# Feature-major input and result, pre-tiled weights, and norm statistics spread among the matmuls of a two-layer trunk

### Which function is being tuned?

```python
def rmsnorm(x, w):
    xf = x.astype(jnp.float32)
    y = xf * lax.rsqrt(jnp.mean(xf * xf, axis=-1, keepdims=True) + NORM_EPS)
    return (y * w.astype(jnp.float32)).astype(x.dtype)
...
def sq_relu_mlp(h, w_up, w_down):
    return jnp.square(jax.nn.relu(h @ w_up)) @ w_down
...
    for layer in range(DEPTH):          # DEPTH = 2
        h = rmsnorm(x, norm_w[layer, 0])
        if layer % 2 == 0:
            proj = h @ w_in_even[j]     # 1024 x 3096
...                                     # gated linear attention, forgetting attention
            mix = jnp.concatenate([out_a, out_b], axis=-1) @ w_out_even[j]
        else:
            proj = h @ w_in_odd[j]      # 1024 x 2560
...                                     # chunked attention, RG-LRU
            mix = jnp.concatenate([out_c, out_d], axis=-1) @ w_out_odd[j]
        x = x + rmsnorm(mix, norm_w[layer, 1])
        h = rmsnorm(x, norm_w[layer, 2])
        x = x + rmsnorm(sq_relu_mlp(h, w_mlp_up[layer], w_mlp_down[layer]), norm_w[layer, 3])
```

### What was edited?

The host hands x over with features on partitions and takes the result in that layout, so the transposes and copies at both ends are gone; x goes straight into `xT`, and the result is stored from `xT` by halves of a block. The weights come as 47 tiles whose rows are contiguous, and five of them are cast directly into SBUF, so that the first projections use no `wsb`. There are four square buffers `sqt`. In the output projection and the MLP the sums of squares stand singly between groups of eight matmuls, and the post-norm's inverse root of an MLP block is formed in the up phase of the next. The next layer's first norm is computed inside the MLP of layer 0 for the first three blocks, and inside the chunked attention for the fourth.

```diff
+    PRE = [(0, 0, 0), (0, 0, 1), (0, 0, 2), (0, 0, 3), (0, 2, 0), (0, 2, 1), (0, 2, 2), (1, 0, 0), (0, 2, 3), (1, 0, 1),
+           (1, 0, 2), (1, 0, 3), (1, 2, 0), (1, 2, 1), (1, 2, 2), (1, 2, 3)]
...
 
-        xT = sb("xT", [128, 8, T], F32)
...
-                ncols = PIECES[piece][1]
-                e.wait_ge(s_cv[piece % 4], 16 * (piece // 4 + 1))
-                e.dma_start(out=wbuf[k % 3][:, :, 0:ncols],
-                            in_=wsb[piece][:, 0:8 * ncols].rearrange("p (k n) -> p k n", k=8)).then_inc(s_wl[k % 3], 16)
-
...
+                e.wait_ge(s_cv[piece % 4], 16 * ((piece - FIRST_CONVERTED) // 4 + 1))
+                e.dma_start(out=wbuf[k % 3][:, :, :], in_=wsb[piece].rearrange("p (k n) -> p k n", k=8)).then_inc(s_wl[k % 3], 16)
+
+            for i in range(4):
+                e.dma_start(out=xT[:, 0, 2 * i:2 * i + 2, :], in_=x_d[:, 0, 2 * i:2 * i + 2, :]).then_inc(s_x0[i], 16)
...
-            for tt in range(NT):
-                if tt >= 6:
-                    e.wait_ge(s_tp, 2 * (tt - 6) + 2)
-                e.dma_start(out=xs[tt % 6], in_=x_d[tok(tt), :]).then_inc(s_xs[tt % 6], 16)
-
...
+            for n in range(1, NB):
+                e.dma_start(out=xT[:, n, :, :], in_=x_d[:, n, :, :]).then_inc(s_x[n], 16)
...
-            for tt in range(NT):
-                e.wait_ge(s_oa, tt + 1)
-                e.wait_ge(s_ov, tt + 1)
-                e.dma_start(out=out_d[tok(tt), :], in_=ys[tt % 6]).then_inc(s_os[tt % 6], 16)
-            for i in range(6):
-                e.wait_ge(s_os[i], 16 * (3 if i < 4 else 2))
+            for n in range(NB):
+                for hf in range(2):
+                    e.wait_ge(s_res, 24 + 2 * n + hf + 1)
+                    e.dma_start(out=out_d[:, n, 4 * hf:4 * hf + 4, :], in_=xT[:, n, 4 * hf:4 * hf + 4, :]).then_inc(s_os, 16)
...
-            def convert(i):
-                src, ncols = PIECES[i]
-                if i >= 4:
-                    e.wait_ge(s_cv[i % 4], 16 * (i // 4))
-                e.dma_start(out=wsb[i][:, 0:8 * ncols].rearrange("p (k n) -> p k n", k=8),
-                            in_=src.rearrange("(k p) n -> p k n", p=128)).then_inc(s_cv[i % 4], 16)
+            def convert(piece):
+                j = piece - FIRST_CONVERTED
+                if j >= 4:
+                    e.wait_ge(s_cv[piece % 4], 16 * (j // 4))
+                e.dma_start(out=wsb[piece], in_=wp_d[piece]).then_inc(s_cv[piece % 4], 16)
+
+            def load(k, piece):
+                e.dma_start(out=wbuf[k % 3][:, :, :], in_=wp_d[piece].rearrange("p (k n) -> p k n", k=8)).then_inc(s_wd[k], 16)
 
             e.dma_start(out=cb16[:], in_=consts_d[:, :]).then_inc(s_cb, 16)
-            for i in range(5):
-                convert(i)
-
-            for i in range(6):
-                e.wait_ge(s_xs[i], 16 * (3 if i < 4 else 2))
-            e.wait_ge(s_wk, 16)
-            for i in range(3):
-                e.wait_ge(s_wl[i], 16)
-            e.wait_ge(s_fw, 16)
-            for i in range(5, 50):
-                convert(i)
+            e.dma_start(out=waf[:, :, :], in_=waf_d[:, :].rearrange("p (k n) -> p k n", k=8)).then_inc(s_af, 16)
+            e.dma_start(out=kq, in_=wp_d[P_KQ].rearrange("p (k n) -> p k n", k=8)).then_inc(s_kq, 16)
+            load(K_R, P_R)
+            load(K_V, P_V)
+            load(K_FQ, P_FQ)
+            e.wait_ge(s_i0, 8 * 3 + 7)
+            load(K_FK, P_FK)
+            for piece in range(FIRST_CONVERTED, PIECES):
+                convert(piece)
...
-            e.wait_ge(s_const, 32)
-            for tt in range(NT):
-                e.wait_ge(s_xs[tt % 6], 16 * (tt // 6 + 1))
-                for half in range(2):
-                    b = 2 * (tt % 2) + half
-                    if tt >= 2:
-                        e.wait_ge(s_txd if half else s_txa, tt - 1)
-                    for c4 in range(4):
-                        c = half * 4 + c4
-                        ins = e.transpose(out=banks[b][:, c4 * 128:(c4 + 1) * 128], in_=xs[tt % 6][:, c * 128:(c + 1) * 128], identity=ident_f[:])
-                    ins.then_inc(s_tp, 1)
...
             pre_stats(5)
-            wq, wa, wr = wbuf[0], wbuf[1], wbuf[2]
-            e.wait_ge(s_txa, 16)
-            e.wait_ge(s_txd, 16)
...
-                            if pending:
+                            if m == 1 and n > 0:
+                                e.wait_ge(s_lp, 8 * l + n)
+                            if m > 0:
                                 sum_squares(2, m == 1, False)
-                            pending = True
+                            if m > 0 and n == 2:
+                                sum_squares(3, m == 1, False)
                     sum_squares(2, False, True)
-                    pending = False
                     if n == 2:
-                        pre_stats(3)
+                        sum_squares(3, False, True)
...
-                            over_h(f % 2, lambda c: w[:, c, f4 * 128:(f4 + 1) * 128], n, 4 + 8 * l + n, wait_h=(f == 0)).then_inc(s_u, 1)
-                    if n + 1 < NB:
-                        pre_stats(2)
-                    pending = False
+                            if f == 1 and l == 0 and n >= 2:
+                                e.wait_ge(s_ln, PRE.index((1, 0, n - 2)) + 1)
+                            over_h(f % 2, lambda c: w[:, c, f4 * 128:(f4 + 1) * 128], n, PRE.index((l, 2, n)), wait_h=(f == 0)).then_inc(s_u, 1)
+                            if n > 0 and f < 4:
+                                sum_squares(3, False, f == 3)
...
-                                if mg == 1 and fg == 0 and m4 == 1:
-                                    sum_squares(3, False, False)
...
-                        for m4 in range(3 if mg == 0 else 4):
-                            sum_squares(3, mg == 0 and m4 == 0, mg == 1 and m4 == 3)
+
+                                k = 4 * fg + m4
+                                if mg == 0 and k < 8 and n + 1 < NB:
+                                    sum_squares(2, k == 0, k == 7)
+                                if mg == 0 and k >= 8 and l == 0 and n > 0:
+                                    sum_squares(1, k == 8, k == 15)
+                                if mg == 1 and 1 <= k <= 4:
+                                    if k == 1 and n > 0:
+                                        e.wait_ge(s_lp, 8 * l + 4 + n)
+                                    sum_squares(3, k == 1, False)
+                for m4 in range(4):
+                    sum_squares(3, False, m4 == 3)
...
-            for n in range(NB):
-                pre_stats(4 + n % 2)
+            e.wait_ge(s_lp, 8)
...
+                over_h(0, lambda c: wcq[:, c, wc], n, PRE.index((1, 0, n)), wait_h=(hp == 0)).then_inc(s_ci, 1)
+                if p == 2:
+                    e.wait_ge(s_ln, PRE.index((1, 0, 3)) + 1)
+                over_h(1, lambda c: wck[:, c, wc], n, 0).then_inc(s_ci, 1)
...
+                    if hp == 0 and it == 5:
+                        e.wait_ge(s_cia, 8)
+                        pre_stats(1)
...
-            for tt in range(NT):
-                for half in range(2):
...
-                        ins = e.transpose(out=banks[b][:, tok(c4)], in_=xT[:, c, tok(tt)], identity=ident_f[:])
-                    ins.then_inc(s_ot, 1)
...
             def square(src):
                 i = at["sq"]
                 at["sq"] += 1
-                if i >= 2:
-                    e.wait_ge(s_st, i - 1)
-                e.activation(out=sqt[i % 2][:], in_=src, func=AF.Square).then_inc(s_sq, 1)
...
+                if i >= SQ:
+                    e.wait_ge(s_st, i - SQ + 1)
+                e.activation(out=sqt[i % SQ][:], in_=src, func=AF.Square).then_inc(s_sq, 1)
+
+            def rsqrt_of(dst, bank, upto, s_half, k, s_done):
+                e.wait_ge(s_st, upto)
+                e.activation(out=dst, in_=banks[bank][:, :], func=AF.Ln, scale=1.0 / D, bias=EPS).then_inc(s_half, 1)
+                e.wait_ge(s_half, k + 1)
                 e.activation(out=dst, in_=dst, func=AF.Exp, scale=-0.5).then_inc(s_done, 1)
...
-            pre_norm(0, 5)
+                rsqrt_of(rstd[p % 2][:, :], bank, upto, s_ln, p, s_rp)
...
+                    if n == 2:
+                        e.wait_ge(s_res, 16 * l + 2)
...
                         e.activation(out=y32s[n % 2][:, m, :], in_=banks[m % 2][:, :], func=AF.Identity, scale=nwcol(l, 1, m)).then_inc(s_oe, 1)
-                    rsqrt_of(prs2[n % 2], 2, 1.0 / D, s_pr)
+                        if n == 2:
+                            square(xT[:, 0, m, :])
+                    rsqrt_of(prs2[n % 2], 2, at["sq"] - (1 if n == 2 else 0), s_lp, 8 * l + n, s_pr)
                     if n == 2:
-                        e.wait_ge(s_res, 16 * l + 2)
-                        pre_norm(0, 3)
+                        pre_rstd(l, 2, 0, 3, at["sq"])
...
                         e.activation(out=ftmp[f % 2][:, :], in_=banks[f % 2][:, :], func=AF.Relu).then_inc(s_ur, 1)
```

(144 more changed lines are left out.)

96 lines of the change are left out of this document (28 added, 68 removed).

### What does the profiler show before the change?

How to read it: one execution, slowest core, us unless ns; L and a number is a source line. 1 busy time by engine, 2 the same in 40 slices (tenths; PEclk the granted TensorE clock), 3 DMA queues, 4 the chain that set the end, 5 groups by cost and what they waited for, 6 DMA issues and landing times.

```text
span 2306.6 us, 30761 instructions; the slowest of 8 cores (2291.6 to 2306.6 us)
## 1 busy us (share of the span) xinstructions
PE 1885.0 (82%) x10256; PEld 907.3 (39%) x10256; DVE 720.0 (31%) x999; ACT 1057.7 (46%) x1960; POOL 51.8 (2%) x72
## 2 busy tenths in 40 slices
PE   5286658788889899999998588865667999999996
PEld 3033323343433344444443366642223444444444
DVE  1134651111104522414143411136645303223223
ACT  2064537577676322222224466667765313232322
POOL 0000000000000100000000000000000000000000
PEclk7597878788989999999998799987778999999998
DMA  9799999997013434343443000010022333333444
GB/s 186 60 107 144 107 122 108 104 107 80 4 70 102 131 128 146 128 146 128 146 146 110 1 2 2 2 56 0 1 91 92 137 130 144 128 145 125 145 152 157
DMA packets 85223, 231.62 MB, mean 100 GB/s; under 512 B 10561, under 2 KB 61010, under 8 KB 65362
## 3 DMA queue, kind: packets, MB, share of 16 engines
q1 hardware_dynamic: 31506, 179.54, 22.9%
q0 software_dynamic: 53568, 50.13, 21.3%
HBM read 271.35 MB, written 57.72 MB: 143 GB/s over the span
## 4 chain that ended last, share of the span: by engine, by line
PE 70%; ACT 11%; DVE 6%; issue 6%; DMA 3%; another core or an unknown queue 1%; SPq 1%; ACTq 0%; DVEq 0%
PE bank L457 26%; PE bank L714 20%; PE bank L677 5%; PE bank L645 5%; PE bank L447 3%; PE bank L633 3%; ACT sqt L863 3%; DMA arena<-x 2%; PE bank L782 1%; PE bank L750 1%; DVE arena L1248 1%; ACT arena L1002 1%; PE bank L766 1%; PE bank L768 1%
## 5 line engine op out<-in xcount | busy, mean ns | idle before, releaser
L457 PE MATMUL bank<-hT,wbuf 128*128 128x512 bf16 x3040 | 708.7, 394 | 96.9 <-DVE hT L1189 45.4
L457 PEld LDWEIGHTS bank<-hT,wbuf 128*128 128x128 bf16 x3040 | 304.4, 101 | 486.9 <-issue 165.8
L714 PE MATMUL bank<-mixT,wbuf 128*128 128x512 bf16 x2048 | 454.2, 384 | 0.0
L1322 DVE TENSOR_TENSOR mixT<-ftmp 128x512 bf16<-128x512 f32 x256 | 176.9, 692 | 589.2 <-ACT ftmp L1046 589.2
L714 PEld LDWEIGHTS bank<-mixT,wbuf 128*128 128x128 bf16 x2048 | 201.8, 99 | 247.1 <-issue 11.8
L1046 ACT ACTIVATE ftmp<-bank 128x512 f32<-128x512 f32 x256 | 152.6, 597 | 306.2 <-PE bank L457 283.7
L863 ACT ACTIVATE sqt<-bank 128x512 bf16<-128x512 f32 x128 | 76.4, 597 | 462.4 <-PE bank L714 361.4
L1002 ACT ACTIVATE arena<-bank,ncum_p 128x512 bf16<-128x512 f32 (+1 forms) x320 | 177.7, 631 | 20.6 <-PE bank L635 10.6
L447 PE MATMUL bank<-sqt,cb 128*128 128x512 bf16 x272 | 115.3, 442 | 87.1 <-ACT sqt L863 70.0
L645 PE MATMUL bank<-arena 128*128 128x512 bf16 (+1 forms) x320 | 131.1, 414 | 45.4 <-ACT arena L1002 41.8
L677 PE MATMUL bank<-mixT,wbuf 128*128 128x512 bf16 x512 | 129.3, 401 | 12.7 <-DVE mixT L1424 9.8
(11 more groups left out here) (149 smaller groups left out, 1622.2 us busy)
## 6 DMA issues: line engine op xcount, KB each, us to landing
wbuf<-wsb SPq DMA_DIRECT2D x154, 1024.0 KB, 4.9
wsb<-w_up POOLq DMA_DIRECT2D x16, 1024.0 KB, 43.1
wsb<-w_dn POOLq DMA_DIRECT2D x16, 1024.0 KB, 41.7
wsb<-w_in POOLq DMA_DIRECT2D x10, 1024.0 KB, 38.7
arena<-x SPq DMA_DIRECT2D x16, 512.0 KB, 13.4
out<-arena SPq DMA_DIRECT2D x16, 512.0 KB, 6.5
wsb<-w_out POOLq DMA_DIRECT2D x4, 1024.0 KB, 36.4
wsb<-w_in POOLq DMA_DIRECT2D x2, 512.0 KB, 35.2
```

The lines of the kernel that those rows point to most:

```text
L457: ins = e.matmul(banks[bank][0:rows, :], lhsT=w_of(c), rhs=hT[:, c, blk(n)], start=(c == 0), stop=(c == 7))
L714: ins = e.matmul(banks[4 + m4][:, :], lhsT=w[:, f8, m4 * 128:(m4 + 1) * 128], rhs=uT[:, f, :], start=(fg == 0 and f8 == 0), stop=(fg == 3 ...
L1322: e.tensor_tensor(out=uT[:, f, :], in0=ftmp[f % 2][:, :], in1=ftmp[f % 2][:, :], op=ALU.mult).then_inc(s_uq, 1)
```

### What were the times without the change?

| What | us |
|---|---|
| Median of 3 timed runs | 2305.19 |
| The profiled execution's own time | 2308.31 |
| Its span on the slowest core (core 1) | 2306.6 |

### Did it help?

New time over old: 0.9473, so faster.

The changed kernel takes 2190.11 us in the median of 4 timed runs (2178.98 to 2345.01), against 2305.35 us of the kernel before (2304.6 to 2306.34). The ratio is 0.9473, with a 95% interval from 0.9414 to 0.9532, so some 121 us are gone. The profiled execution took 2179.74 us, and its slowest core spans 2177.9 us.

The account below looks back on a forecast made before the run. Outside the mixers it took TensorE as the bound, losing time waiting for norms or first weights; savings of 62, 18, 43, 20 and 10 us summed to 153 us, giving 2152 us, range 2105 to 2200 us.

Parts of the forecast that it names:

- Start: Before the first projection: 2 MB of x and one 2 MB weight tile suffice, remaining loads run beside the projection; 62 us saved.
- Output projections and MLPs: Both layers: sums spread among matmuls, 1.7 us per eight, replace halts of 9.1 and 6.7 us; 18 and 43 us saved.
- Between the layers: TensorE's 45.4 us wait for normed input shrinks to about 23 us; chunked attention pays some 4 us; 20 us saved.
- End: After the last layer: transposes and copies go, a 1 MB store stays where the last store took 7.38 us; 10 us saved.
- the attention of layer 0: Mixer of layer 0: the prediction said the change leaves the mixers alone and gave it no term.

### Why the prediction of the time held, and which of its terms did not

The main cause of the gain is that TensorE halts less for norms, for the first weights and for the result's way out. Of the 128.7 us between the two spans, the start gives 59.8 us, the two output projections with their MLPs 65.4 us, the halt between the layers 26.3 us and the end 22.2 us; 45.0 us are given back, 35.1 of them in the attention of layer 0. The forecast was 2152 us, 153 us less than before; the ratio of 0.9473 makes it about 121 us. It lay on the right side and in its range of 2105 to 2200 us, but 32 us too low. One missing term is larger than that, and 12 us more than forecast at the end made up for a part of it, so the closeness of the sum is partly luck.

**Start: 62 us forecast, 59.8 measured.** The step was that the first projection waits for weights on their way through a cast in HBM, and that afterwards only the bytes of one block of x and one tile count (5 MB at 180 GB/s, 30 us). The number came out, the reason only in part. With the first tiles sent through HBM again the projection started at 74.2 us instead of 41.7, and the kernel took 2205 to 2209 us instead of 2177 to 2200. But there the first cast had ended by 21.9 us, and its load landed 52.1 us after its issue behind 6 MB of x in one queue, so the detour and its place in the queue cost 32.5 us together, and no run parts them. In the changed kernel the block of x, its inverse root and the first tile were there at about 20.1 us, and the projection began 21.6 us later, behind small loads that shared the DMA engines (96% busy in the first 41.5 us) with the other tiles and blocks: some 8.3 MB written at 200 GB/s. The remaining loads thus stood before the projection and not beside it, and that the term is right is partly luck. The trace names a 2 KB load as the last wait, but with the small loads issued first the projection started at 44.8 us, and x was last instead: the last name in the chain wasn't the cause.

**Output projections and MLPs: 18 and 43 us forecast, 65.4 measured.** The step was that eight sums spread among matmuls cost 8 x 0.22 us instead of a halt of 6.7 us between up and down or 9.1 us in the output projection. The trace shows just that: 0.22 us each, no halt between up and down, and 2.4 us in the output projection. But the forecast put the gain down to the place of the sums alone, and that was incomplete. With the sums in one piece and four square buffers the two stretches lost 36.0 of the 65.4 us (the kernel took 2215 us); with the sums spread and only two buffers they lost 38.0 us (2224 us). Without either half less than 30 us of the gain stay. Both runs keep the post-norm's inverse root in the next up phase, which no run puts back; in the kernel before, ScalarE ended that root some 0.6 us before TensorE had a first tile for it, so it held nothing there. A spread sum keeps its buffer longer, so it needs more of them; a lump with more buffers still waits for ScalarE, 5.6 us where it was 6.2 in the same layer.

**Between the layers: 20 us forecast, 26.3 less 9.3 = 17.0 measured.** The sum was near, but by luck. It started from a wait of 45.4 us for the normed input between the layers, and that wait stands before the first projection; between the layers TensorE's last wait was 17.3 us, for VectorE's constants, behind 32 sums that ran one after another. The price for the fourth block's norm in chunked attention was too small (4 us). What the gain was put down to didn't hold either: with this norm computed between the layers again, the span was 2181.0 instead of 2177.9 us. The halt grew by 21.5 us, and 12.5 us in chunked attention and 6.2 us before it came back. Against the kernel before, the rest of the gain here must lie elsewhere; the halt is 36.7 us there and 31.8 us in this run with four buffers and the norm in between, so 4.9 us of it is not the early norm, and chunked attention is 3.3 us shorter in it than there. What brought these is not shown.

**End: 10 us forecast, 22.2 measured.** The step took over 7.4 us for the last store, and a tail behind it. Stores straight from the residual in 1 MB halves landed in 3.9 us, and the last one ran under 5 us behind the last add. This term was too small by 12 us.

**What was missing: the attention of layer 0, 0 us forecast, 35.1 us slower.** The prediction said that the mixers are left alone. Their instructions are; their loads are not. Weight tiles with contiguous rows made the casts run in packets of 21.7 KB instead of 1.0 KB, and the loads that something waits for, on the other queue, landed later: the value weights of the forgetting attention took 38.4 us instead of 11.6, a 1 KB row of the forget gate 22.8 us instead of about 7.3, and TensorE waited 24.4 and 28.6 us for them. With the casts read by runs of 2 KB again, and nothing else changed, the value weights took 12.6 us and the row 7.5, the stretch fell from 611.2 to 564.9 us, and the kernel took 2134 to 2135 us, a ratio of 0.9226 (0.9165 to 0.9287). This is 44 us paid for next to nothing, since the 42 casts were issued within 374 us in large packets and 385 us in small ones. Only the step to two square buffers cost as much: 45 us, 38.0 of them in the output projections and MLPs.

The Trainium skill (DMA: Bandwidth & Descriptors, section Queues, rings and completion order) says that a DMA engine goes round the queues it has work for and drains a whole packet of one before it turns to the next. The landing times of the value weights agree with it: 38.4 us beside packets of 21.7 KB, 12.6 us beside packets of 1.0 KB. The same page of the Trainium skill (section Rules for kernel authors) asks for at least 1 MiB in one DMA for bandwidth; each cast wrote 1024 KB in either form, so that rule doesn't tell the two apart.

### What carries over to other kernels?

When a layout makes background transfers more contiguous, look at what the packets of that queue do to the small loads that something waits for, not only at its bandwidth. Sums that wait on another engine belong one by one between matmuls, with as many buffers as that placement holds back; measure the two together, since less than half of the gain was left without either. Moving work out of a halt into a stage that is nearly full can cost there what it saves, as the early norm did: 21.5 us against 18.7.

### What was not expected of the hardware?

The same 1 MB load took 11.6 and 12.6 us beside casts with packets of 1.0 KB and 38.4 us beside packets of 21.7 KB, at nearly the same rate of casts (1 MB written in 9.2 us with the small packets, 8.9 us with the large ones). The two 1 MB stores at the end, with no other transfer of their core beside them, landed in 3.9 us, while all eight together had a median of 12.7 us. TensorE's granted clock in the forgetting attention was 0.80 of full speed when it waited for these loads and 0.86 when it did not.
